# Layer 0's modulation loaded as bf16 column pieces, x modulated block by block as it leaves PSUM, the sample state loaded early as bf16, and the first scores issued later

**Trace summary.** One profiled execution on the slowest core, in us unless ns is written; L12 is line 12 of the kernel. 1 busy time (PEld: TensorE's weight loads), 2 busy tenths in 40 slices (PEclk: granted clock), 3 DMA queues, 4 the chain that ended last, 5 costly groups with the idle time before them and its releaser, 6 DMA issues.

```text
span 1632.1 us, 27905 instructions; the slowest of 8 cores (1620.3 to 1632.1 us)
## 1 busy us (share of the span) xinstructions
PE 1518.5 (93%) x8674; PEld 734.5 (45%) x8674; DVE 876.9 (54%) x1632; ACT 642.5 (39%) x1492; POOL 344.7 (21%) x410
## 2 busy tenths in 40 slices
PE   4788999999899999999877999999989999999997
PEld 1244444555444444444433444445544444444443
DVE  1266575677534444444678756667764344443455
ACT  5173614666432222222556253366653222222244
POOL 0010012555200101000443000155541000100036
PEclk9898999999999999999999999999999999999999
DMA  8944413222908366252965023312277004313057
GB/s 257 197 95 63 61 24 58 41 40 54 141 19 113 40 103 74 43 78 27 226 220 111 1 33 55 52 28 46 52 108 102 1 2 64 44 23 52 1 178 249
DMA packets 156655, 129.58 MB, mean 79 GB/s; under 512 B 63540, under 2 KB 144004, under 8 KB 155488
## 3 DMA queue, kind: packets, MB, share of 16 engines
q0 software_dynamic: 80368, 56.99, 25.9%
q1 hardware_dynamic: 76144, 70.81, 15.7%
HBM read 151.87 MB, written 19.78 MB: 105 GB/s over the span
## 4 chain that ended last, share of the span: by engine, by line
PE 77%; DVE 8%; ACT 5%; issue 4%; DMA 4%; POOL 1%; SPq 1%; DVEq 0%; ACTq 0%; POOLq 0%
PE bank L354 71%; DMA arena<-w_in 2%; DMA arena<-ada_w 1%; PE bank L620 1%; PE bank L622 1%; DVE arena L1278 1%; DVE arena L1382 1%; PE bank L628 1%; DVE arena L1196 1%; DVE arena L1394 1%; DVE arena L1415 1%; DMA arena<-sgla 1%; DVE arena L1366 1%; ACT arena L876 1%; ACT arena L879 1%
## 5 line engine op out<-in xcount | busy, mean ns | idle before, releaser
L354 PE MATMUL bank<-arena 128*128 128x512 bf16 (+2 forms) x7456 | 1393.2, 346 | 15.8 <-DVE arena L1235 5.2
L354 PEld LDWEIGHTS bank<-arena 128*128 128x128 bf16 (+1 forms) x7456 | 634.7, 99 | 719.6 <-issue 49.0
L1348 DVE TENSOR_TENSOR arena<-bank,arena 128x512 f32<-128x512 f32 (+1 forms) x240 | 142.6, 598 | 319.5 <-PE bank L354 312.9
L933 ACT ACTIVATE arena<-bank 128x512 f32<-128x512 f32 (+1 forms) x240 | 125.1, 522 | 445.7 <-PE bank L354 243.5
L1586 POOL TENSOR_TENSOR arena<-arena 128x1024 f32<-128x1024 f32 (+1 forms) x34 | 84.6, 2490 | 154.8 <-DVE arena L1366 88.3
L1520 POOL TENSOR_SCALAR arena<-arena 128x256 bf16<-128x256 f32 x120 | 108.6, 921 | 40.2 <-DVE arena L1310 40.2
L1250 DVE TENSOR_TENSOR arena<-arena,bank 128x512 bf16<-128x512 bf16 (+1 forms) x80 | 46.0, 593 | 65.8 <-ACT bank L844 65.8
L1455 POOL DMA_DIRECT2D arena<-w_oa x8 | 6.1, 766 | 317.4 <-PE bank L354 317.4
L844 ACT ACTIVATE bank<-bank 128x512 f32<-128x512 f32 (+1 forms) x80 | 39.4, 508 | 70.9 <-PE bank L354 70.9
L1394 DVE SCALAR_TENSOR_TENSOR arena<-bank,arena 128x512 f32<-128x512 f32 (+1 forms) x68 | 47.9, 745 | 34.5 <-ACT arena L980 34.5
L1470 POOL DMA_DIRECT2D arena<-w_in x22 | 19.7, 900 | 213.1 <-PE bank L354 114.6
(11 more groups left out here) (147 smaller groups left out, 1159.0 us busy)
## 6 DMA issues: line engine op xcount, KB each, us to landing
arena<-w_in POOLq DMA_DIRECT2D x22, 1024.0 KB, 15.2
arena<-xin SPq DMA_DIRECT2D x32, 512.0 KB, 11.7
arena<-w_in POOLq DMA_DIRECT2D x24, 512.0 KB, 14.5
arena<-ada_w SPq DMA_DIRECT2D x8, 1024.0 KB, 13.6
arena<-ada_w POOLq DMA_DIRECT2D x8, 1024.0 KB, 15.0
x1s<-arena SPq DMA_DIRECT2D x16, 512.0 KB, 4.7
arena<-x1s SPq DMA_DIRECT2D x16, 512.0 KB, 6.5
y<-arena SPq DMA_DIRECT2D x16, 512.0 KB, 3.7
```

The costliest lines, as they stand in the source:

```text
L354: ins = pe.matmul(out, lhsT=lhs(k), rhs=rhs(k), start=(k == 0), stop=(k == n - 1))
L933: act.activation(out=gsg[i][:, 0:Wd], in_=banks[bank("M.g", l, dm, bi, i)][:, 0:Wd], func=AF.Sigmoid).then_inc(*ev("act_M", "M.sig", l, dm ...
L1348: dve.tensor_tensor(out=t_, in0=p, in1=gsg[i][:, 0:Wd], op=ALU.mult).then_inc(*ev("dve_M", "M.mul", l, dm, bi, i))
```

**Starting point.**

- time, 3 runs: median (lowest to highest): 1698.85 us (1630.55 to 1822.74)
- profiled execution: time / span: 1633.63 us / 1632.1 us
- span of the cores in it: 1620.3 to 1632.1 us
- granted TensorE clock of the cores in it: 0.979 to 0.986 of full speed

**Computes.**

```python
def ada_modulation(c, w, b):                     # c (B,1024), w (1024,3072)
    shift, scale, gate = split(silu(c) @ w + b)

def mixer_layer(x, c, pool_hist, gla_state, ...):
    shift, scale, gate = ada_modulation(c, ada_w, ada_b)
    h = rmsnorm(x, pre_g) * (1.0 + scale) + shift
    a, g_a, u, v_b, g_b, q, k, v_c, g_c, z_lr, g_m = split_cols(h @ w_in)
    y_a, new_hist = pool_mixer(a, pool_hist, ...)        # trailing means of 2/4/8/16, a linear per group
    y_a = y_a * silu(g_a)
    y_b, v_rows = sgu_mixer(u, v_b, ...)                 # u * (tril(W) @ layernorm(v_b) + b)
    y_b = y_b * silu(g_b)
    log_a = log_sigmoid(z_lr @ wa2 + ba) / 16.0
    o, new_state = gla_scan(q * DK**-0.5, k, v_c, log_a, gla_state)   # S_t = a_t S_(t-1) + k_t^T v_t, o_t = q_t S_t
    y_c = rmsnorm(o, gla_g) * silu(g_c)
    m = sum of sigmoid(g_m[i]) * (y_i @ w_o[i]) over the three branches
    return x + gate * rmsnorm(m @ w_out, post_g), new_hist, new_state, v_rows
```

**Patch.** Layer 0's modulation weight is loaded by four converting DMAs in GpSimd's queue (`pool_adah`), each 1024 x 512 as bf16, around the load of the weight "a". Its product is formed directly as columns (`pe_adah`: 32 products of two columns a piece), in two halves of the channels. x is transposed by blocks of 512 rows, two channel groups to a bank, and `scale` and `shift` are applied on the way out of PSUM: by ScalarE, and for half of block 0 by VectorE. Block 0's four "a" projections run in two halves of the contraction in the head. After the first eight x tiles, SyncE loads the small vectors, then waits for the weight "ga", then loads the other nine. The reciprocal roots of those nine are formed on GpSimd with `pow`; for the first eight in groups of four on ScalarE. In C, the sample state is loaded as bf16 by a DMA of its own at the start of the stage (`Sb2`, moved to its own space), and tile 0's scores are issued after the next pair of q and k projections. In B, the normalised v rows of the samples are written after the first block item. Everything else stays.

```diff
-    w(0, "a", 0 * K8, K8, ("adaw", 4))
+    w(0, "a", 0 * K8, K8)
...
-        modr = r([2, 2048], F32)
...
-        adach = [r([128, 2048], F32) for _ in range(4)]
+        adab = [r([128, 8, 512], BF16) for _ in range(4)]
...
-        ring = {"main": [0, 1, 2, 3, 4, 5, 6, 7], "six": [0, 1, 2, 3, 4, 5], "acc": [6, 7]}
+        ring = {"main": [0, 1, 2, 3, 4, 5, 6, 7], "head": [0, 1, 2, 3, 4, 5, 6], "six": [0, 1, 2, 3, 4, 5], "acc": [6, 7]}
...
+        X_SQ = {4: (8, 9), 5: (10, 11), 7: (16, 12), 8: (13, 14), 9: (15,)}
+        X_T = {0: 1, 7: 2, 9: 4, 11: 3}
...
-        def pe_x0(pe, t):
...
+        def pe_x0(pe, bi, pair, of):
+            c0, Wd, tl = BLOCKS[bi]
+            R = TILES[tl[-1]][1]
+            b = fill(pe, of, ("tp", 0, bi, pair), ("P0.hm", bi, 2 * pair + 1))
+            pv = pbf(b).rearrange("p (k t) -> p k t", t=512)
+            for j, t in enumerate(tl):
+                pe.wait_ge(*at("P0.xn", 0, t))
+                for kk in range(2):
+                    k = 2 * pair + kk
+                    ins = pe.transpose(out=pv[:, kk, j * 128:j * 128 + R], in_=xnb0[xslot(t)][0:R, k * 128:(k + 1) * 128],
+                                       identity=ident_b[0:R, 0:R])
+            ins.then_inc(*ev("pe_P0", "P0.full", 0, bi, pair))
+        def pe_adah(pe, cg):
+            pe.wait_ge(*at("adah", cg))
+            for j in range(4 * cg, 4 * cg + 4):
+                jj = j - 4 * cg
+                ins = mm8(pe, banks[7][:, 2 * j:2 * j + 2], lambda k: adab[cg][:, k, jj * 128:(jj + 1) * 128],
+                          lambda k: scT[:, k, :])
+            ins.then_inc(*ev("pe_ada", "adah.full", cg))
+        def pe_A0_half(pe, ks):
+            wa = W[0, "a"]
+            for g in range(4):
+                for k in ks:
+                    ins = pe.matmul(banks[bank("A.a", 0, g)][:, :], lhsT=wa[:, k, g * 128:(g + 1) * 128],
+                                    rhs=hT[:, k, 0:512], start=(k == 0), stop=(k == 7))
+                if ks[-1] == 7:
+                    ins.then_inc(*ev("pe_A", "A.full.a", 0, g))
         def pe_head(pe):
             pe.wait_ge(*at("identb"))
+            for pair in range(4):
+                pe_x0(pe, 0, pair, "head")
             pe.wait_ge(*at("scT"))
-            for t in range(4):
...
+            pe_adah(pe, 2)
+            pe_adah(pe, 0)
+            pe.wait_ge(*at("w", 0, "a"))
+            pe.wait_ge(*at("P0.hm", 0, 1))
+            pe.wait_ge(*at("P0.hm", 0, 3))
+            for g in range(4):
+                fill(pe, "head", ("A.a", 0, g), ("A.copied", 0, g))
+            pe_A0_half(pe, (0, 1, 2, 3))
+            pe.wait_ge(*at("modh", 0))
+            pe_adah(pe, 3)
+            pe_adah(pe, 1)
+            pe.wait_ge(*at("P0.hm", 0, 5))
+            pe.wait_ge(*at("P0.hm", 0, 7))
+            pe_A0_half(pe, (4, 5, 6, 7))
+            emptied[7] = ("modh", 1)
+            turn["main"] = 3
         def pe_late(pe, it):
-            for t in {5: (8, 9, 10, 11), 8: (16, 12, 13, 14), 9: (15,)}.get(it, ()):
-                pe_x0(pe, t)
+            if it in X_T:
+                for pair in range(4):
+                    pe_x0(pe, X_T[it], pair, "main")
...
-                    if it == 0:
...
+                    if l == 0:
+                        pe_late(pe, it)
+                        if g == 0 and it > 0:
+                            pe.wait_ge(*at("P0.hm", bi, 7))
+                    else:
+                        if it == 0:
+                            pe.wait_ge(*at("w", l, "a"))
+                        if g == 0:
+                            pe.wait_ge(*at("P0.hT", l, tl[-1]))
+                    if l == 1 or it >= 4:
+                        b = fill(pe, "main", ("A.a", l, it), ("A.copied", l, it))
+                        mm8(pe, banks[b][:, 0:Wd], lambda k: wa[:, k, gs], lambda k: hT[:, k, c0:c0 + Wd]).then_inc(
+                            *ev("pe_A", "A.full.a", l, it))
                     if it == 0:
                         pe.wait_ge(*at("w", l, "ga"))
                     b = fill(pe, "main", ("A.g", l, it), ("A.silu", l, it))
                     mm8(pe, banks[b][:, 0:Wd], lambda k: wg[:, k, gs], lambda k: hT[:, k, c0:c0 + Wd]).then_inc(
                         *ev("pe_A", "A.full.g", l, it))
-                    if l == 0:
-                        pe_late(pe, it)
...
+        def pe_C_qk(pe, l, u):
+            bi, h, c0, Wd, tl = unit(u)
+            for nm in ("q", "k"):
+                b = fill(pe, "six", ("C." + nm, l, u), ("C." + nm, l, u))
+                mm8(pe, banks[b][:, 0:Wd], lambda k: W[l, nm][:, k, h * 128:(h + 1) * 128],
+                    lambda k: hT[:, k, c0:c0 + Wd]).then_inc(*ev("pe_C", "C.full." + nm, l, u))
...
+                if t == 0:
+                    pe_C_qk(pe, l, s + 4)
...
-                u = s + 4
...
+                if 0 <= s + 4 < NU and t != 0:
+                    pe_C_qk(pe, l, s + 4)
                 if 0 <= t < NTILE:
...
+            n = XSEQ.index(t)
+            act.activation(out=junk0[0:R, :], in_=xt[n % 8][0:R, :], func=AF.Square, scale=1.0 / 32.0,
+                           accum_out=ssx[0:R, n:n + 1]).then_inc(*ev("act_P0", "P0.sq", 0, t))
+        def act_x0_rstd(act, t0, t1):
+            act.wait_ge(*at("P0.sq", 0, t1 - 1))
+            act.activation(out=rsx[:, t0:t1], in_=ssx[:, t0:t1], func=AF.Ln, bias=epsc).then_inc(
                 *ev("act_P0", "P0.ln", 0, t0))
             act.wait_ge(*at("P0.ln", 0, t0))
-            act.activation(out=rsx[0:R, t0:t1], in_=rsx[0:R, t0:t1], func=AF.Exp, scale=-0.5).then_inc(
+            act.activation(out=rsx[:, t0:t1], in_=rsx[:, t0:t1], func=AF.Exp, scale=-0.5).then_inc(
                 *ev("act_P0", "P0.rstd", 0, t0))
             for t in range(t0, t1):
                 table[("P0.rstd", 0, t)] = table[("P0.rstd", 0, t0)]
-        def act_x0_raw(act, t):
...
+        def x0_out(bi, k):
+            return pbf(bank("tp", 0, bi, k // 2)).rearrange("p (k t) -> p k t", t=512)[:, k % 2, 0:BLOCKS[bi][1]]
+        def act_x0_mod(act, bi, ks):
+            c0, Wd, tl = BLOCKS[bi]
+            sq = 1 if bi == 4 else 0
+            for k in ks:
+                if k % 2 == 0:
+                    act.wait_ge(*at("P0.full", 0, bi, k // 2))
+                    act.wait_ge(*at("modh", k // 4))
+                act.activation(out=hT[:, k, c0:c0 + Wd], in_=x0_out(bi, k), func=AF.Identity,
+                               scale=modcs[0][:, 8 + k, sq:sq + 1], bias=modcs[0][:, k, sq:sq + 1]).then_inc(
+                    *ev("act_P0", "P0.hm", bi, k))
         def act_head(act):
-            for _, s, t in steps(8, (3, 1, 0)):
-                if s == 0:
+            for h in range(2):
+                for t in range(4 * h, 4 * h + 4):
                     act_x0_sq(act, t)
-                elif s == 1:
...
+                act_x0_rstd(act, 4 * h, 4 * h + 4)
+            act_x0_mod(act, 0, (0, 1))
+            act_x0_mod(act, 0, (4, 5))
...
+                    if l == 0 and it == 0:
+                        for i in range(4):
+                            act_A_copy(act, 0, i)
+                    if l == 0 and it in X_T:
+                        act_x0_mod(act, X_T[it], range(8))
+                    if l == 1 or it >= 4:
...
-                        act_late(act, it)
+                        for t in X_SQ.get(it, ()):
+                            act_x0_sq(act, t)
...
-        def dve_x0_mod(dve, bi):
...
+        def dve_x0_mod(dve, ks):
+            for k in ks:
+                if k % 2 == 0:
+                    dve.wait_ge(*at("P0.full", 0, 0, k // 2))
+                    dve.wait_ge(*at("modh", k // 4))
+                dve.tensor_scalar(out=hT[:, k, 0:512], in0=x0_out(0, k), scalar1=modcs[0][:, 8 + k, 0:1],
+                                  scalar2=modcs[0][:, k, 0:1], op0=ALU.mult, op1=ALU.add).then_inc(
+                    *ev("dve_P0", "P0.hm", 0, k))
+        def dve_adah(dve, h):
+            mc, ad = modcs[0], adcs[0]
+            dve.wait_ge(*at("adah.full", h + 2))
+            dve.wait_ge(*at("adah.full", h))
+            for cg in (h + 2, h):
+                j0 = 4 * cg
+                ins = dve.tensor_tensor(out=mc[:, j0:j0 + 4, :], in0=banks[7][:, 2 * j0:2 * j0 + 8].rearrange("p (j s) -> p j s", s=2),
+                                        in1=ad[:, j0:j0 + 4].unsqueeze(2).broadcast_to([128, 4, 2]), op=ALU.add)
+                if cg >= 2:
+                    ins.then_inc(*ev("dve_ada", "modh.add", h))
+                    dve.wait_ge(*at("modh.add", h))
+                    dve.scalar_tensor_tensor(out=mc[:, j0:j0 + 4, :], in0=mc[:, j0:j0 + 4, :], scalar=1.0,
+                                             in1=ad[:, 16 + j0:20 + j0].unsqueeze(2).broadcast_to([128, 4, 2]), op0=ALU.add,
+                                             op1=ALU.mult).then_inc(*ev("dve_ada", "modh.s", h))
+                else:
+                    ins.then_inc(*ev("dve_ada", "modh", h))
         def dve_head(dve):
-            for t in range(8):
```

(114 more changed lines are left out.)

67 lines of the change are left out of this document (5 added, 62 removed).

**Estimate beforehand.** Loads were taken to bound the kernel until layer 0's A stage runs, TensorE afterwards. Gains of 10 + 5 + 10 + 1 = 26 us from about 1,631 us gave 1605 us, range 1588 to 1626 us.

**Outcome.** Slower: a run takes 0.69% more time than it did.

| | before | changed |
|---|---|---|
| time, first set of runs, median | 1635.17 us (1630.55 to 1822.74) | 1646.45 us (1643.63 to 1885.43) |
| ratio to before, with its interval | | 1.0069 [1.0057, 1.0081] |
| profiled execution: time / span | 1633.63 / 1632.1 us | 1643.93 / 1642.4 us |
| the same kernel, unchanged, on a second chip | 1635.06 us | 1627.63 us, ratio 0.9955 [0.9941, 0.9970] |
| and on a third | 1633.9 us | 1626.57 us, ratio 0.9972 [0.9946, 0.9998] |

The account below looks back on a forecast made before the run.

Parts of the forecast that it names:

- The start: Head of layer 0: first gate projection near 71 us against about 76, four A projections done instead of one; 10 us gained.
- the shares of the queues: Head loads: by queue rows a converting load of 1.05 MB costs about 7.8 us of all engines, plain loads 3.6 us a MB.
- the nearest row: ScalarE in stage A: profile row pricing each of eight modulated evictions in a row at 0.52 us.
- Holes in A: Stage A: TensorE's 5.9 us wait for normalised rows shrinks as exponent tables leave ScalarE's path, despite eight evictions; 5 us gained.
- GLA, 10 us in two layers: Each layer: early state and projection pair before the scores remove waits of 3.2 and 2.6 us; about 10 us in two layers.
- The sample rows: Stage B: writing the samples' normalised v rows after the first block item gives 1 us.
- The forecast's own counter-case: Head and stage A: six converting loads take 15 us each, evictions hold every A block; start 95 us, time 1640 us.

Follow-up runs that it names:

- the first four runs: GLA and gating parts alone against the kernel before, 0.9975; changed kernel with 24-turn holds on odd cores, 1.0037, on all, 1.0037; with 60 f32 products, 0.9948.

**Why the prediction was wrong, and what it had right.**

The forecast was 26 us faster, 1605 us, added up from an earlier start (10 us), fewer holes in stage A (5 us), two waits gone from the gated linear attention, GLA, of each layer (10 us) and the sample rows moved (1 us); the measured set came out 11 us slower (1646.45 against 1635.17 us, ratio 1.0069). Two things are in this, and they are of different kinds.

**The main cause of the measured outcome is the granted clock, which the sum did not have at all.** In the profiled execution six of eight cores are granted 0.81 of 2.4 GHz, neither of the clock's two levels of 1.2 and 2.4 GHz, from 111 to 270 us, but for two stretches of 6.8 us at 0.50 (the other two cores fell to 0.50 in both places as well). Core 2 of them issues 510 products in the 120 us in which the undisturbed core 0 issues 626, and the six end near 1641 us where cores 0 and 1 end near 1620 us. The slowest core is the metric, so one such pair is enough. It struck pairs of neighbours (0 and 1, 2 and 3, and so on), in all four comparable runs of the first set, while the kernel before took 1630.6 to 1635.8 us in its four beside them; in none of six on a second chip, in two of twelve on a third; in the 55 comparable runs of the kernel before for which cores were listed no core fell under 0.979 or took over 1638 us. Where it stays away the change is faster: 0.9955 [0.9941, 0.9970] and 0.9972 [0.9946, 0.9998]. So it comes with the change, but not in every execution. Which part brings it is not shown: the GLA and gating parts alone were without it in nine runs, but beside them, on the same chip, the whole change, with TensorE held ahead of block 1 or with f32 products in the waits of the head, was without it in 24 runs as well. The Trainium skill (TensorE: Matmul & The Clock Gate, Seeing it yourself) tells of a limiter on peak current that takes a whole die to 13/16, which is the 0.812 seen here, and holds it while the load lasts. The level agrees. The extent and the duration don't: here it took pairs, the trace showing cores 0 and 1 at full clock beside cores 2 and 3 of their die at 0.81, and let go at 270 us, ahead of the long dense stretch from 440 us on, which ran at 0.99 in core 2.

What sets it off stays open. In the one trace that has it, the cores were 1.9 us apart at block 2, each by its own time since its first instruction, and in traces without it, of this kernel and its variants, 3.9 us or more; but no run with it was traced again, and the distance of the cores in time is not shown. With the odd cores held back 14 us, or all cores, no lower clock came, but none came either when the changed kernel was repeated without a hold, on another chip.

**The sum itself was too large.** Without the lower clock the slowest core gains 7 us (span 1633.7 to 1626.5 us, mean of the runs on the second chip), the mean core 5.7 us (VectorE's last product at 1620.7 us in the first trace before and 1615.0 us in the second chip's), not 26, and the time stays above the forecast's range, which ended at 1626 us. Term by term:

- *The start, 10 us: failed.* "The first gate projection starts near 71 us, against about 76": it started at 76.3 us in core 0, at 74.7 us in the mean of the second chip's eight cores. Nor was it 76 us before: the 24 products that follow the wait for a weight at 73.4 us in the slowest core begin with this projection, and the mean of the eight cores was 72.5 us. So the gate starts 2.2 us later and not 5 us earlier, and only the three "a" projections done ahead of it are won. The last modulation piece landed at 64.9 us, where the shares of the queues had put it near 58 us. The small loads, which were to leave the way, had not all left it: up to 65 us core 0's engines moved 5.33 MB by plain loads, 1.1 MB more than the eight x tiles, and 5.99 MB by converting ones, some 0.75 MB more than the five of 1.05 MB, so part of what is queued behind the piece went beside it (a queue's packets, MB and share):

```profile
q0 software_dynamic: 6117, 5.99, 71.5%
q1 hardware_dynamic: 4412, 5.33, 31.9%
```

The second half of the "a" projections then ran at 1.2 GHz up to 73.8 us (granted clock 0.50), and TensorE had been idle for most of the time before: 15 products in 5.93 us, against 3.62 us for as many at 2.4 GHz. After it the gates' silu stood behind eight evictions in ScalarE, 5.46 us for the eight, or 0.68 us each where the nearest row had given 0.52 us, and a table load of 1.28 us. With four "a" projections done instead of one, block 1 begins 1.2 us earlier than before, mean of eight cores.
- *Holes in A, 5 us gained: failed, and here a wait grew.* TensorE's wait for normalised rows, which the sum had at 5.9 us and took away for the most part, came to 7.1 us in core 0. From block 1 to block 2 the change gives 3.3 us (21.9 us instead of 25.2). From block 2 to the sample block it takes 4.5 us back (22.5 instead of 18.0). The expected cause of the gain came true: four table loads of 1.28 us each left ScalarE's path. But the roots of the late x tiles moved to GpSimd, and the chain of waits of core 0 shows the root of the sample tile in its queue behind the issues of four weight loads.

```profile
110.18 0.18 POOL arena L1605
...
110.84 0.54 POOL arena L1514
111.38 0.42 issue
111.81 0.88 POOL arena L1514
112.69 0.20 POOL arena L1492
112.89 0.65 issue
113.53 0.90 POOL arena L1514
...
114.51 0.23 POOL arena L1585
...
114.88 0.73 POOL arena L1588
...
115.77 0.76 DVE arena L1062
...
116.67 0.99 PE bank L426 x8
```

L1514 and L1492 issue weights, from 110.8 to 114.4 us. L1585 and L1588 form the root, L1062 normalises the tile, and TensorE, idle for 4.9 us, goes on at 116.7 us. Without the four issues the root could have begun some 3.6 us earlier (an estimate from these rows; no run moved it). At the end of stage A the changed kernel stands at 159.0 us, the one before at 158.3 us: all of the start's gain is gone.

- *GLA, 10 us in two layers: right in kind, too large.* Both waits that were to go went, 3.2 us for the state and 2.6 us for the first scores. What was missed is the scores' mask in VectorE: for tile 0 it had been hidden behind the projection pair, which now stands ahead of the scores, and for the sample tile behind the wait for the state. TensorE now waits for it both times, 1.3 us each. And layer 1 is more than the forecast's "a little cheaper": there the first scores had waited only 1.4 to 1.5 us, and in layer 0 the wait had a second price. Behind it core 1 was granted 0.50 from 282.6 to 286.0 us (every other core 3.4 us of it as well), and the projection pair took 5.30 us, where in layer 1 it took 3.62 us. With the wait gone it takes 3.69 us in layer 0 too. Core 1, two lines of the kernel before and one of the changed kernel on the second chip:

```profile
281.30 0.38 PE L602 MATMUL bank<-arena 128*128 128x128 bf16 x4 [2.58 <-ACT arena L876]
281.52 5.30 PE L354 MATMUL bank<-arena 128*128 128x512 bf16 x16
...
284.06 3.69 PE L352 MATMUL bank<-arena 128*128 128x512 bf16 x16
```

The stage gained 4.0 us in layer 0 and 1.7 us in layer 1.
- *The sample rows, 1 us: failed.* They moved out of one wait and into another, 2.7 us ahead of stage B's third item. B takes 98.8 us instead of 98.4 in layer 0, and 0.4 us less in layer 1.

The marks add up: 0.7 us lost by the end of A, nothing in the two B stages, 5.7 us won in GLA, 0.7 us in the rest, together 5.7 us of the mean core. The slowest gained a little more, as the cores now lie 5.9 us apart at the end and not 11.8.

The forecast's own counter-case, 1640 us, lay near the measured number for another reason: it had the start slip to 95 us and every A block stall. Neither happened, so that nearness is luck.

**What to carry to other kernels.**

Look at the span and clock of every core before explaining a time: one pair at 0.81 for 160 us cost 20 us here, more than all the planned gains brought. Repeat the kernel without the added edit beside the experiments, on the same chip, before one of them is called a cure; for the first four runs here that is missing. When a short operation on a critical path is moved to a queue, look at what stands ahead of it there: four weight issues, 3.6 us together, stood ahead of a root that takes 1.0 us, and TensorE was idle for 4.9 us. And price a wait by its layer and by the clock behind it: the wait for the first scores was 2.6 us in layer 0, with 3.4 us at 1.2 GHz behind it, and 1.5 us in layer 1, with none.

**What the runs showed of the hardware that was not expected.**

- A granted clock of 0.812 for about 158 us took pairs of cores, not a die, in six of 22 comparable executions of one program and in none of 55 of the kernel before, and ended at 269 to 270 us in all six cores of the one trace that has it, each by its own time.
- A wait of TensorE of 2.8 us in stage B was followed by 3.4 us at 0.50 in all eight cores of the kernel with the GLA and gating parts alone, and 16 products took 5.30 us; in the whole change the same wait, 2.7 us, was not, and they took 3.62 us.
- An empty loop turn on TensorE (one no-op and the step back) took 0.6 us: 23 turns more set an odd core back by 13.7 us.
- A 128x512 eviction from a bf16 bank with scale and bias per partition took 0.68 us on ScalarE, the plain f32 one 0.52 us.
- The products of a modulation piece, 32 of 128x2, took 0.99 us for 1.05 MB of weights: formed as columns they are short beside their load, of which the last two landed 7.0 us apart.
